# Rotating seven of eight query and key blocks by accumulating transfers in a fused two-block transformer kernel

**Profiler page.** The page is one execution under the profiler, slowest core; times in us unless marked ns, Lnnn a source line. Parts: engine busy times, 40 slices in busy tenths (PEclk is TensorE's granted clock), DMA queues, the critical chain, the costliest instruction groups (busy, mean ns, idle before and its releaser), DMA issues.

```text
span 1141.6 us, 15883 instructions
## 1 busy us (share of the span) xinstructions
PE 1118.6 (98%) x6253; PEld 929.3 (81%) x6253; DVE 834.5 (73%) x1363; ACT 585.3 (51%) x907; POOL 56.9 (5%) x105
## 2 busy tenths in 40 slices
PE   8999999999999999999999899999999998999997
PEld 7857568888878887888888788888879877888886
DVE  6678359878776776798878889787884567656664
ACT  7354455454446675645444574444466566544442
POOL 1101000000000000110000000000011000000000
PEclk9999999999999999999999999999999999999999
DMA  9527269987744435798786359878635443755531
GB/s 338 170 98 253 58 241 359 330 307 272 281 148 149 147 115 181 282 403 305 271 309 237 133 186 394 298 273 308 234 127 215 157 148 98 280 197 200 184 111 37
DMA packets 39578, 252.19 MB, mean 221 GB/s; under 512 B 6744, under 2 KB 6944, under 8 KB 10832
## 3 DMA queue, kind: packets, MB, share of 16 engines
q1 hardware_dynamic: 26928, 189.67, 46.6%
q0 software_dynamic: 12576, 61.51, 14.7%
HBM read 249.37 MB, written 4.25 MB: 222 GB/s over the span
## 4 chain that ended last, share of the span: by engine, by line
PE 87%; DVE 7%; ACT 3%; issue 2%; DMA 1%; POOL 0%; DVEq 0%; ACTq 0%
PE bank L1398 51%; PE bank L1549 25%; PE bank L1842 2%; PE bank L1601 2%; PE bank L1626 1%; PE bank L1664 1%; PE bank L1823 1%; PE bank L1482 1%; DVE wlo L859 1%; PE bank L1913 1%; ACT vo L559 1%; DVE x L882 1%; DMA u<-qk 1%; DVE work L880 1%; DVE us L917 1%
## 5 line engine op out<-in xcount | busy, mean ns | idle before, releaser
L859 DVE TENSOR_TENSOR wlo<-raw,whi 128x2048 fp32r<-128x2048 f32 x141 | 321.3, 2283 | 58.6 <-ACT whi L549 58.5
L549 ACT ACTIVATE whi<-raw 128x2048 fp32r<-128x2048 f32 x141 | 267.9, 1904 | 2.0 <-DMA raw<-in_stream 1.1
L1398 PE MATMUL bank<-whi,hh 128*128 128x512 f32 x544 | 214.0, 393 | 0.0
L1398 PE MATMUL bank<-wlo,hh 128*128 128x512 f32 x544 | 212.4, 390 | 0.0
L1398 PE MATMUL bank<-whi,hl 128*128 128x512 f32 x544 | 211.8, 389 | 0.0
L1549 PE MATMUL bank<-us,whi 128*128 128x512 f32 x832 | 197.0, 389 | 0.0
L1549 PEld LDWEIGHTS bank<-us,whi 128*128 128x128 f32 x832 | 156.2, 188 | 32.4
L1398 PE MATMUL bank<-us,whi 128*128 128x256 f32 x880 | 167.4, 290 | 0.0
L1398 PEld LDWEIGHTS bank<-us,whi 128*128 128x128 f32 x880 | 137.2, 191 | 9.1 <-issue 8.2
L1398 PE MATMUL bank<-whi,us 128*128 128x512 f32 (+2 forms) x384 | 124.1, 392 | 6.7 <-DVE us L917 3.1
L1398 PE MATMUL bank<-us,wlo 128*128 128x256 f32 x440 | 124.3, 282 | 0.0
(11 more groups left out here) (223 smaller groups left out, 1169.2 us busy)
## 6 DMA issues: line engine op xcount, KB each, us to landing
raw<-in_stream SPq DMA_DIRECT2D x176, 1024.0 KB, 5.0
qk<-in_w_mod POOLq DMA_DIRECT2D x48, 1024.0 KB, 5.5
bias_rows<-bias_heads POOLq DMA_DIRECT2D x4, 768.0 KB, 17.8
u<-bias_rows POOLq DMA_DIRECT2D x16, 128.0 KB, 2.5
vo<-feature_rows POOLq DMA_DIRECT2D x3, 512.0 KB, 10.1
raw<-in_stream SPq DMA_DIRECT2D x2, 696.0 KB, 7.7
x<-in_x SPq DMA_DIRECT2D x2, 512.0 KB, 4.7
cb<-feature_rows POOLq DMA_DIRECT2D x2, 512.0 KB, 6.3
```

The source lines that it names most:

```text
L549: nc.scalar.activation(whi[:, c % RING, 0:w], raw[:, n % RING, 0:w], ACT.Copy).then_inc(hi_ready, 1)
L859: nc.vector.tensor_tensor(wlo[:, c % RING, 0:w], raw[:, raw_index(c) % RING, 0:w], whi[:, c % RING, 0:w].bitcast(fp32), ALU.subtract).then ...
L1398: ins = mm(out, st, mv, start=start and i == 0, stop=stop and i == 2, skip_group_check=True)
```

**Timings so far.**

| what | before |
|---|---|
| median of 3 runs (lowest to highest) | 1146.78 us (1143.13 to 1148.23) |
| profiled execution: time, span | 1143.43 us, 1141.6 us |
| busy share of the span: TensorE, VectorE, ScalarE, GpSimd | 98%, 73%, 51%, 5% |
| granted TensorE clock, of full speed | 0.996 |
| 336 to 450 us, the second mixer: TensorE, VectorE, ScalarE busy | 113.09, 81.76, 76.04 of 114 us |
| 64 KB transfer from `qk` to `qk` on GpSimd's queue, issue to landing | 1.9 us (median) |

**Reference program.**

```python
def diff_mixer(h, w_in, lam, subln_g, w_out, cos, sin, lambda_init):
    proj = jnp.einsum('btd,de->bte', h, w_in)
    q, k, v = jnp.split(proj, 3, axis=-1)
    q = apply_rope(q.reshape(bsz, T, C_HEADS * 2, HEAD_DIM), cos, sin).reshape(bsz, T, C_HEADS, 2, HEAD_DIM)
    k = apply_rope(k.reshape(bsz, T, C_HEADS * 2, HEAD_DIM), cos, sin).reshape(bsz, T, C_HEADS, 2, HEAD_DIM)
    ...
        s = jnp.einsum('bqhcd,bshcd->bhcqs', qb, k) * scale
        p = masked_softmax(s, key_pos[None, :] <= tq[:, None])
        a = p[:, :, 0] - lam_val * p[:, :, 1]
        return jnp.einsum('bhqs,bshe->bqhe', a.astype(v.dtype), v)
    ...
    o = rms_norm(o, subln_g) * (1.0 - lambda_init)
    return jnp.einsum('bte,ed->btd', o.reshape(bsz, T, ODD_MIX), w_out)

def apply_rope(x, cos, sin):
    x1, x2 = jnp.split(x, 2, axis=-1)
    ...
    return jnp.concatenate([x1 * c - x2 * s, x2 * c + x1 * s], axis=-1)
```

**Patch.** For seven of the eight blocks, VectorE writes the cosine part straight to `qk`, and GpSimd's queue adds the four 32-row parts of the sine part to it with four transfers that accumulate. The eighth block (tile 11) keeps the matmul and the copy. The waits for the sum become waits for the transfers (`d_rot`) where scores read `qk`, and for VectorE's step (`d_t2`) where only the bank has to be free. Nearly all places in the three tables change.

```diff
-D_PE = {"score": {0: (4, 2), 1: (5, 0), 2: (6, 2), 3: (8, 0), 4: (8, 3), 5: (9, 1), 6: (12, 2), 7: (13, 0)},
-        "turn": {0: (5, 3), 1: (6, 1), 2: (8, 0), 3: (8, 3), 4: (10, 2), 5: (11, 0), 6: (13, 2), 7: (13, 3)},
-        "value": {0: (6, 0), 1: (7, 0), 2: (8, 3), 3: (9, 1), 4: (11, 0), 5: (11, 1), 6: (13, 3), 7: (14, 0)},
-        "out": {0: (7, 2), 1: (10, 0), 2: (12, 0), 3: (14, 3)}}
-D_ACT = {"exps": {0: (5, 0), 1: (5, 3), 2: (6, 2), 3: (8, 0), 4: (9, 0), 5: (10, 0), 6: (13, 0), 7: (13, 0)},
-        "copy": {0: (5, 3), 1: (6, 1), 2: (8, 0), 3: (8, 2), 4: (10, 2), 5: (11, 0), 6: (13, 2), 7: (13, 3)},
-        "upper": {0: (8, 0), 1: (10, 0), 2: (12, 0), 3: (15, 3)},
-        "square": {0: (7, 0), 1: (9, 1), 2: (11, 1), 3: (14, 0)},
-        "root": {0: (7, 0), 1: (9, 2), 2: (11, 1), 3: (14, 0)}}
-D_DVE = {"max": {0: (4, 2), 1: (5, 2), 2: (6, 3), 3: (8, 0), 4: (9, 0), 5: (10, 2), 6: (12, 3), 7: (13, 0)},
-        "lower": {0: (8, 1), 1: (10, 2), 2: (12, 1), 3: (15, 2)},
-        "join": {0: (5, 3), 1: (6, 1), 2: (7, 2), 3: (8, 3), 4: (9, 2), 5: (10, 3), 6: (13, 1), 7: (13, 2)},
-        "mean": {0: (7, 0), 1: (9, 3), 2: (11, 3), 3: (14, 1)},
-        "scale": {0: (7, 0), 1: (10, 0), 2: (11, 3), 3: (14, 2)}}
+D_PE = {"score": {0: (5, 0), 1: (5, 0), 2: (7, 1), 3: (8, 1), 4: (8, 1), 5: (8, 1), 6: (12, 2), 7: (12, 2)},
+        "turn": {0: (6, 0), 1: (6, 3), 2: (8, 1), 3: (8, 3), 4: (9, 3), 5: (11, 0), 6: (13, 2), 7: (13, 3)},
+        "value": {0: (6, 3), 1: (7, 0), 2: (8, 3), 3: (9, 0), 4: (11, 0), 5: (11, 1), 6: (14, 0), 7: (14, 0)},
+        "out": {0: (8, 0), 1: (10, 0), 2: (12, 0), 3: (14, 3)}}
+D_ACT = {"exps": {0: (5, 2), 1: (6, 0), 2: (7, 1), 3: (8, 0), 4: (9, 0), 5: (10, 1), 6: (13, 1), 7: (13, 1)},
+        "copy": {0: (5, 3), 1: (6, 3), 2: (7, 2), 3: (9, 0), 4: (9, 3), 5: (11, 0), 6: (13, 3), 7: (14, 0)},
+        "upper": {0: (7, 3), 1: (10, 1), 2: (13, 2), 3: (15, 0)},
+        "square": {0: (6, 3), 1: (9, 1), 2: (11, 2), 3: (14, 1)},
+        "root": {0: (7, 0), 1: (9, 2), 2: (12, 0), 3: (14, 3)}}
+D_DVE = {"max": {0: (4, 3), 1: (5, 2), 2: (7, 0), 3: (8, 0), 4: (8, 2), 5: (9, 2), 6: (12, 2), 7: (12, 2)},
+        "lower": {0: (8, 1), 1: (10, 2), 2: (14, 1), 3: (15, 1)},
+        "join": {0: (5, 0), 1: (6, 0), 2: (7, 3), 3: (8, 2), 4: (9, 2), 5: (10, 3), 6: (13, 2), 7: (13, 3)},
+        "mean": {0: (7, 0), 1: (9, 2), 2: (11, 3), 3: (14, 2)},
+        "scale": {0: (7, 1), 1: (9, 3), 2: (11, 3), 3: (15, 1)}}
...
         gate_exp = sem("gate_exp")
         d_t2, d_sw, d_add, d_v = sem("d_t2"), sem("d_sw"), sem("d_add"), sem("d_v")
+        d_rot = [sem(f"d_rot{i}") for i in range(2)]
...
                 pool.dma_start(bass.AP(gdram.tensor, 128 * 512 * h, [[128 * 512, 4], [512, 128], [1, 384]]),
                                bdram[h:h + 4, :].unsqueeze(1).to_broadcast([4, 128, 384])).then_inc(bias_out, 16)
+            def rotate(r):
+
+                j = FEATURES[r]
+                pool.wait_ge(d_t2, r + 1)
+                for s in range(4):
+                    here, there = slice(32 * s, 32 * s + 32), slice(32 * (s ^ 1), 32 * (s ^ 1) + 32)
+                    pool.dma_start(qk[there, 2 * j:2 * j + 2, :],
+                                   work[here, 2 + r % 2, :].rearrange("p (b n) -> p b n", b=2),
+                                   accum_op=ALU.add).then_inc(d_rot[r % 2], 16)
+
             for m in range(3):
                 if m == 0:
                     pool.wait_ge(plain_used, NPLAIN)
                 elif m == 1:
+                    for r in range(7):
+                        rotate(r)
                     pool.wait_ge(used, LAST_OF[3] + 1)
                 else:
                     pool.wait_ge(used, LAST_OF[6] + 1)
...
                     value_copy(i // 8, 0, 0, DIFF + i, d_v)
                 elif (i, q) in ((2, 0), (10, 0)):
                     value_copy(i // 8, 1, 0, DIFF + i - 1, d_v)
-                if q == 1 and 1 <= i <= 12 and MIXER[i - 1][0] == "f":
+                if (i, q) == (12, 1):
                     _, j, k = MIXER[i - 1]
-                    r = FEATURES.index(j)
-                    act.wait_ge(d_sw, r + 1)
+                    act.wait_ge(d_sw, 1)
                     nc.scalar.activation(qk[:, 2 * j:2 * j + 2, :], bank[k][:, :].rearrange("p (b n) -> p b n", b=2), ACT.Copy)\
                         .then_inc(d_add, 1)
                 for j in due(D_ACT, "upper", i, q):
...
                     scalar=scale, in1=out_part(j, True).bitcast(fp32), op0=ALU.mult, op1=ALU.subtract)\
                     .then_inc(ol_ready, 1)
-            def rope_in_place(b, q, r, n=2):
+            def rope_in_place(b, q, r, n=2, out=None):
                 cs = con[:, (C_COSQ if q else C_COS):][:, 0:T].unsqueeze(1).to_broadcast([128, n, T])
                 sn = con[:, (C_SINQ if q else C_SIN):][:, 0:T].unsqueeze(1).to_broadcast([128, n, T])
                 src = b[:, 0:256 * n].rearrange("p (b n) -> p b n", b=n)
                 t2 = work[:, 2 + r % 2, 0:256 * n].rearrange("p (b n) -> p b n", b=n)
                 link(nc.vector.tensor_tensor(t2, src, sn, ALU.mult))
-                return nc.vector.tensor_tensor(src, src, cs, ALU.mult)
+                return nc.vector.tensor_tensor(src if out is None else out, src, cs, ALU.mult)
             nc.vector.memset(one, 1.0).then_inc(col_ready, 1)
             nc.vector.memset(work[:, 0, :], 0.0).then_inc(zeros, 1)
...
                 if feature and q == 0:
                     dve.wait_ge(used, DIFF + i)
                     if r >= 2:
-                        dve.wait_ge(d_sw, r - 1)
-                    rope_in_place(bank[k], j < 4, r).then_inc(d_t2, 1)
+                        dve.wait_ge(d_rot[r % 2], 64 * (r // 2))
+                    rope_in_place(bank[k], j < 4, r, out=None if r == 7 else qk[:, 2 * j:2 * j + 2, :]).then_inc(d_t2, 1)
                 for p in due(D_DVE, "join", i, q):
                     combine(p)
                 for j in due(D_DVE, "mean", i, q):
...
                         pe.wait_ge(e_ir, 4)
                 else:
                     qb, kb = p, 8 + p
-                    pe.wait_ge(d_add if ph == "d" else b_copied, 2 * (p // 2) + 2)
+                    if ph == "b":
+                        pe.wait_ge(b_copied, 2 * (p // 2) + 2)
+                    else:
+                        pe.wait_ge(d_rot[0], 64 * (p // 2 + 1))
+                        pe.wait_ge(*((d_add, 1) if p >= 6 else (d_rot[1], 64 * (p // 2 + 1))))
                 if p:
                     pe.wait_ge(s_max[ph], 2 * p)
                 for t, (c0, c1) in enumerate(((0, 128), (128, 384))):
...
                     if c == 0 and q == 1:
                         pe.wait_ge(d_v if ph == "d" else b_v, 4)
                     elif c == 0 and q < 3:
-                        pe.wait_ge(d_add if ph == "d" else b_copied, 7 + q // 2)
+                        pe.wait_ge(*((b_copied, 7 + q // 2) if ph == "b" else (d_add, 1) if q else (d_t2, 7)))
                 for c in range(3):
                     pe.wait_ge(lo_ready, m0 + c + 1)
...
                             ins.then_inc(v_ps, 1)
             def dswap(i, q):
-                if q == 1 and i <= 12 and MIXER[i - 1][0] == "f":
+                if (i, q) == (12, 1):
                     _, j, k = MIXER[i - 1]
                     r = FEATURES.index(j)
                     pe.wait_ge(d_t2, r + 1)
...
                     both_halves(DIFF, 2)
                 elif kind == "v" and j == 1:
                     if k == 0:
-                        pe.wait_ge(d_add, 5)
+                        pe.wait_ge(d_t2, 5)
                     rows_of_values(DIFF + i, k, steps)
                 elif kind == "f":
                     pe.wait_ge(lo_ready, DIFF + i + 1)
...
                     if i in (3, 4, 10):
                         pe.wait_ge(d_v, {3: 1, 4: 2, 10: 3}[i])
                     elif i > 2:
-                        pe.wait_ge(d_add, {5: 1, 6: 3, 7: 4, 11: 6}[i])
+                        pe.wait_ge(d_t2, {5: 1, 6: 3, 7: 4, 11: 6}[i])
                     features(DIFF + i, bank[k], steps=steps if i > 2 else None).then_inc(used, 1)
             project_beside(MLP1 - 4, "d", 0, 3, dswap)
             mlp(1, False)
```

**After the run.** Slower: a run takes 0.59% more time than it did.

The change made the kernel slower by 0.6%: 1152.78 us (median of 4 runs, 1151.58 to 1153.18) against 1146.01 us (4 runs, 1143.13 to 1148.23); the ratio is 1.0059, with a 95% interval from 1.0034 to 1.0084. The profiled execution took 1153.18 us with a span of 1151.4 us. It lies 9.8 us above the profiled one of before, more than the medians do, because that one is among the quicker executions of before and this one is the slowest of its four.

A forecast was written before the change was run, and what follows sets the result against it. TensorE was taken to bound the second mixer, busy 113.09 of 114 us. A gain of some 7.5 us and losses of 1.3 + 1.3 + 4.4 + 0.5 = 7.5 us cancel, leaning slow: 1148 us, range 1140 to 1156.

The forecast's parts named there:

- a gain and a loss: Second mixer: seven swaps, short waits and a new order save some 7.5 us; waits at the new places cost 7.5 us.
- The way to a slowdown that the prediction called the strongest: Accumulation takes 9 us rather than 4 to 5, TensorE waits some 4 us more at both close places: 1156 us.
- seven swaps: Removed from TensorE's chain in the second mixer: the first two hold it 1.12 us each, five others 0.86; 6.5 us.
- Scores 0 and 1 together: Second mixer: a score reuses the banks of the one before and waits for its maxima, about 1.3 us.
- scores 6 and 7: Second mixer: now standing together, so the later waits for the maxima of the one before, about 1.3 us.
- The wait for the rotation at tile 5: The second rotation, 4 to 5 us long, has about 4.3 us there, so it costs some 0.5 us.
- the new order of the last head's steps: Second mixer: a part of the gain, should save about 0.5 us.
- The 0.6 us of short waits: Second mixer: short waits before the first two swaps, expected to go with them, 0.6 us.
- The wait at tile 8: Scores 3, 4 and 5 together: score 5 waits about 4.4 us for maxima 4, block 5's rotation mostly hidden.
- both its terms: Length of a rotation, 4 to 5 us: four issues of 0.52 us and a landing of about 1.9 us.

**Why the prediction was right and where it was wrong.**

The forecast was 1148 us in a range of 1140 to 1156: a gain and a loss of some 7.5 us each, with a lean of about one to the slow side. 1152.78 us lies in the range, but the loss is 6.8 us by the medians and 9.9 us in the profiled mixer. "Within half a per cent" had the largest chance, 0.52; the measured 0.6% lies just outside it, and its interval (0.34 to 0.84%) reaches to both sides. The gain came nearly as summed; the losses did not, so the number lies in the range by the width of the range more than by the sum. The way to a slowdown that the prediction called the strongest, accumulation of 9 us, did not happen either: the rotations that scores waited for took 5.1 and 5.6 us from VectorE's last step to the last landing.

**The main cause.** The new order puts scores 3, 4 and 5 of the second mixer into one place of tile 8, right behind the block whose rotation score 4 needs. TensorE, which was busy for 113.09 of 114.13 us there, waited 5.88 us for the accumulating transfers that rotate this block and 1.34 us for the maxima between scores 4 and 5, and came out at half clock. In the whole mixer TensorE stood idle for 10.5 us more than before and lost 5.8 us to the half clock, against 6.5 us that seven swaps had cost. With scores 4 and 5 moved to tile 9, score 3 one quarter earlier and every transfer kept, the mixer took 107.01 us instead of 116.81 (106.93 before), and the kernel 1147.39 us, in a second series 1146.75; some 3 us of that difference are the clock at tile 5, which was not touched.

**What was right.** TensorE bounds the mixer. Seven swaps were worth 6.5 us, as summed; the one that stays took 1.13 instead of 0.86. Scores 0 and 1 together cost 1.35 us of wait, and scores 6 and 7 1.4, against 1.3 forecast for each. The wait for the rotation at tile 5 was 0.95 us against 0.5. The wait for VectorE ahead of the last weight tile fell from 0.9 to 0.3 us, near the 0.5 forecast for the new order of the last head's steps. ScalarE was busy for 72.07 us instead of 76.04, and no wait of TensorE's matmuls in either mixer is for it. The 0.6 us of short waits that the gain also counted are waits of the weight loads; TensorE's matmuls stood idle for only 0.16 us around the first two swaps.

**The wait at tile 8 was named, but sized at 4.4 us by the wrong chain.** A rotation is VectorE's two steps on a block, then four accumulating transfers on GpSimd's queue. The prediction had score 5 wait for maxima 3, their exponentials, join 3 and maxima 4, with the rotation mostly hidden behind them. That chain ran as forecast: maxima 3 began at 397.89, and join 3 ended at 401.99 us, 4.1 us later. But the rotation landed only at 403.60. It was the rotation that ended the wait, at score 4, and only then came the maxima: 5.88 + 1.34 = 7.2 us. VectorE's timeline with the change (L1041 maxima, L1292 the end of the join):

```profile
397.89 0.28 DVE L1041 CUSTOM_DVE_ANT_0 P<-bank,con 128x128 f32<-128x128 f32 x1
...
401.24 0.75 DVE L1292 SCALAR_TENSOR_TENSOR P<-P,rs 128x128 f32<-128x128 f32 x2
```

The rotation came late for two reasons. It took 5.6 us rather than 4 to 5, because both its terms were too small: an accumulating issue takes 0.79 us on GpSimd and not the 0.52 of a plain copy, and an accumulating transfer landed 3.4 us after its issue in the median, not 1.9. Whether the accumulation or the weight stream beside it makes the landing longer is not shown. The Trainium skill, in "DMA: Bandwidth & Descriptors", under the anatomy of one DMA on GpSimd's path, gives about 2.0 us of fixed setup and completion per transfer; the trace has 2.2 us from the end of the fourth issue (401.41) to the last landing (403.60), but the median of 3.4 us is longer than the page's figure. And VectorE began the rotation 1.9 us after TensorE had finished the block (396.56 against 394.63, when its next step began): an earlier join stood ahead in its list, idle for 0.78 us until exponentials came that ScalarE did behind two table loads, and then the join and a weight subtraction had to be done. From the chain of waits with the change:

```profile
389.60 1.28 ACT L796
...
391.11 1.28 ACT L643
...
392.72 1.56 ACT P L643 x7
...
394.30 0.17 DVE rs L1287
...
395.51 1.14 DVE wlo L1014
396.64 0.61 DVE work L1074
```

L796 and the first L643 are the table loads for a square root and for the exponential, L1287 is the start of the join, L1014 the weight subtraction, and L1074 the first step of the rotation.

**The term that was missing is the clock.** The sum priced waits by their length alone. Behind the waits the granted clock was 0.50, half of full speed, and the work there took longer: 48 matmuls 8.09 us instead of 5.76, 12 wide ones 4.27 instead of 2.95, and three scores 1.65 instead of 0.93 each, 2.3 + 1.3 + 2.2 = 5.8 us in all. With the waits filled by matmuls of no use the clock stayed at 1.00 in the mixer, the same 48 and 12 took 5.95 and 2.96 us, and the mixer 113.17 us instead of 116.81. Two stretches at tile 8, of the change and then with the waits filled (the clock is the third number from the end):

```profile
409.00:411.00 2.00, 2.00 (x7) 1.52 (x6) 0.00 (x0) 0.00 (x0) 0.00 (x0) 0.50 0.79 332
...
409.00:411.00 2.00, 2.00 (x11) 1.66 (x10) 1.04 (x1) 0.00 (x0) 0.00 (x0) 1.00 0.56 111
```

The balance closes: 10.5 us more idle, 5.8 for the clock, 0.3 for the slower last swap, less 6.5 for the swaps, is 10.1 us, against 9.9 measured in the mixer. The Trainium skill, in "TensorE: Matmul & The Clock Gate", in the part on the clock gate, has TensorE at 1.2 GHz after idling and at 2.4 GHz after sustained work; these runs agree on the two levels, as a granted clock of 0.50 or 1.00 and 1.65 us against 0.93 for the same eight matmuls show.

**Neither half of the change is good by itself.** With the transfers and the old places the kernel took 1147.84 us (ratio 1.0024, interval 1.0014 to 1.0035): a score that came 1.4 us behind VectorE's last step waited 3.8 us for the transfers. With the new places and the swap it took 1164.67 us (1.0173): TensorE then waited 4.1 us for maxima, 4.1 for a late VectorE ahead of swaps and 3.5 for a late ScalarE copy.

**What stays open.** With the scores of tile 8 apart the mixer is as long as before, not shorter: the 6.5 us saved go into waits of about 0.9 and 1.35 us at tile 5, 1.7 at a turn, 1.35 in the projection and smaller ones. Both its profiles also lose 4 us in the pooling mixer, a later layer whose code is unchanged, at half clock for a part of it; why the clock falls there was not tried. Nor is it shown that the kernel before never loses it: only one profile of it is kept, at 1143.43 us, while 9 of 25 runs of it in one series took 1146.6 to 1148.0 us and the others at most 1145.2.

**What to carry to other kernels.**

A transfer that replaces work on the bounding engine trades its busy time for latency, so before the work is moved, check each reader for the full time from the producer's last step to the last landing (here 5.1 to 5.6 us in the two rotations waited for, four accumulating issues in a row), and count the producer's own lateness in its list. Two steps that share a buffer through another engine should not stand back to back in the list of an engine that has no slack. Price a wait of TensorE at its length plus what the work behind it takes longer where the clock falls: here 5.8 us on top of 10.5 us of added idle time.

**What the runs showed that had not been expected.**

The clock does not follow the wait alone. At tile 5 the change and the kernel with scores 4 and 5 moved to tile 9 (called the scores apart here) have the same waits (0.93 and 1.35 us; 1.10 and 1.35), the same code up to there, and in both profiles of each kernel the clock fell with the change and stayed at 1.00 with the scores apart. With the transfers and the old places a wait of 2.07 us was followed by eight score matmuls at full clock (0.93 us). No run here shows what tells these cases apart.

A kernel that is quicker early can lose it late: in both profiles of the kernel with scores 4 and 5 moved to tile 9 the mixer ended 0.1 to 0.2 us ahead of before, and the pooling mixer, 190 us later, took 4 us longer, in part at half clock.
